# One core, a four-layer stack: ScalarE copies the retention's eight rotated projections out of PSUM, VectorE rotates the copies

## The chip, the cores and the metric

The kernel runs on one core of a Trainium2 chip. The time is device microseconds of one execution, and a kernel is judged by the median of its runs.

## What is computed

Four layers over 512 positions of width 1024. The first two are hybrid layers: retention, multiscale pooling, neighbourhood attention and memory attention side by side, gated and merged, then a feed-forward part. The other two are attention layers and are not touched. What the change touches is the start of the retention in a hybrid layer: queries and keys are projected, and rotated by position.

```python
def rotary(t, pos):
    half = t.shape[-1] // 2
    inv = ROPE_THETA ** (-jnp.arange(half, dtype=jnp.float32) / half)
    ang = pos[:, None] * inv[None, :]
    cos, sin = jnp.cos(ang), jnp.sin(ang)
    tf = t.astype(jnp.float32)
    t1, t2 = tf[..., :half], tf[..., half:]
    return jnp.concatenate([t1 * cos - t2 * sin, t1 * sin + t2 * cos], axis=-1).astype(t.dtype)

def hybrid_layer(x, mem, ...):
    h = rms_norm(x, norm_mix_g)
    proj = h @ w_in
    rq, rk, rv, rg, pv, nq, nk, nv, mq = jnp.split(proj, 9, axis=-1)
    rq_h = rotary(split_heads(rq, RET_HEADS), pos) * (HEAD_DIM ** -0.5)
    rk_h = rotary(split_heads(rk, RET_HEADS), pos)
```

There are four heads of 64, which the kernel takes as two pairs. So a layer has four rotated projections (queries and keys of two pairs), and the two hybrid layers have eight.

## The kernel before

**Tiling.** Everything is held transposed: 128 features on the partitions, 512 positions along the free axis. Weights stream from memory in chunks of 128x1024, one chunk for each 128 output features. GpSimd (POOL) splits every chunk into a rounded half `w_hi` (two TENSOR_SCALAR of 128x512, line 663) and the remainder `w_lo` (four TENSOR_TENSOR of 128x256, line 668); it starts on a chunk when TensorE has given one back (`cdone`), and four split chunks are held. A projection (`linear`, whose matmuls are recorded at line 722) is 24 matmuls of 128x512: eight tiles of the input, three products of halves each.

**Banks.** Projections and transposes go into a ring of four PSUM banks `pa`, taken in the order of the program: item i may start when item i-4 has been read, which its reader tells through the semaphore `pa_done` (`release` in the code). Attention scores go into a ring of two banks, `pd`.

**The order of the work.** Each engine runs its own program in order, and the order around the change is written out by hand: `front` (line 334) is a list of ten steps. In step s every engine does its part of the scores ("S") and of the normalisation ("N") of two attention tiles, then the pieces listed for that step, then the transposes ("T") of the two tiles before and the products with the values ("O") of the two before those. The steps that matter here:

```python
        [(RET, 0, "Cq"), (RET, 0, "Ck"), (na, 1, "Nk")],
        [(RET, 0, "Cg"), (RET, 0, "X"), (RET, 1, "D")],
        [(RET, 1, "X"), (RET, 1, "Cq"), (RET, 1, "Ck")],
        [(na, 1, "Cv")],
        [(na, 1, "Tv"), (RET, 1, "Cg")],
```

These are steps 2 to 6. `Cq` and `Ck` are the projections of a pair's queries and keys; I call the two of step 2 the **first pair** and the two of step 4 the **second pair**. `Nk` is a root mean square norm of other keys: TensorE sums squares into a bank (line 824), ScalarE makes the root, and VectorE reads that bank once more (`rope<-pa,rope`), which frees it. `Cg`, `X` and `D` are a gate's projection and decay tables. `Cv` projects the values of the neighbourhood attention; VectorE multiplies them out of their bank into a buffer (`rooted`, recorded as `work<-pa,rx`), and `Tv` transposes that buffer on TensorE (line 957), which therefore waits for VectorE there.

**The rotation.** `roped` (line 1990) is seven VectorE instructions for each projection. The first multiplies the bank by the cosines into `t`. Four more, of 32 partitions each, multiply the partner half of each head, read from the bank at the other 32 partitions, by the signed sines; the last of these releases the bank. Then come one addition within `t` and one multiplication by the row norms `rx` into the buffer `qk` that the retention reads. In a trace the first five are `t<-pa,rope` (recorded at line 204), the others `t<-t` and `qk<-t,rx` (line 196). ScalarE has nothing to do with these projections.

Of the kernel before, what the change touches and what calls it, by code (L numbers as in the profile page):

```python
# [11 lines left out]
ALU = mybir.AluOpType  # L12
# [3 lines left out]
P = 128  # L16
# [426 lines left out]
def build(nc, dram):  # L443
    ctx = ExitStack()
    with ctx:
        def sb(name, shape, dt=F32):
            return ctx.enter_context(nc.sbuf_tensor(name, shape, dt))

        def sem(name):
            return ctx.enter_context(nc.semaphore(name))  # L450
# [13 lines left out]
        rx = sb("rx", [P, S])  # L464
        pair2 = sb("pair2", [P, 2, S])
        qs = sb("qs", [P, 2, S])
        t = sb("t", [P, 2, S])
# [8 lines left out]
        rope = sb("rope", [P, 4, S])  # L476
# [11 lines left out]
        band, band_keys, band_values = mrg[:, 5, 0:2 * P], mrg[:, 6], mrg[:, 7]  # L488
# [11 lines left out]
        rooted_turns = sq  # L500
# [5 lines left out]
        turned = work[:, 7]  # L506
# [21 lines left out]
        cdone = sem("cdone")  # L528
# [6 lines left out]
        pa_done = [sem(f"pa_done{b}") for b in range(RA)]  # L535
        pd_full, pd_done = sem("pd_full"), sem("pd_done")
        sq_full, sq_used = sem("sq_full"), sem("sq_used")
        qk_full = sem("qk_full")
# [37 lines left out]
        def wait_read(eng, n, i):  # L576

            b, count = n.bank(i)
            eng.wait_ge(pa_done[b], count)
# [744 lines left out]
        def _(act):  # L1324
            n = Counts()
# [29 lines left out]
            def square(src, width=S):  # L1355
                i = n.take("sq_used")
                act.wait_ge(sq_used, n.free("sq_used", i, 2))
                f(sq[:, i % 2, 0:width], src, ACT.Square).then_inc(sq_full, 1)
# [63 lines left out]
            n.latents = {}  # L1422
            n.rooted = []
            n.columns = []

            def swap_columns(ahead, tiles):

                c = n.n["cdone"] + ahead
                n.columns.append(c)
                act.wait_ge(wsplit, n.at("wsplit", c))  # L1430
                for w in (w_hi, w_lo):
                    part = w[:, c % RW].rearrange("p (k n) -> p k n", n=P)[:, 0:tiles]
                    for to, at in ((96, 80), (112, 64)):
                        ins = f(part[:, :, to:to + 16], part[:, :, at:at + 16].bitcast(F32), ACT.Copy)
                ins.then_inc(columns_full, 1)
# [11 lines left out]
            def not_here():  # L1447

                n.take("cdone")
                return n.take("pa_done")  # L1450
# [15 lines left out]
            def piece(ph, p, what):  # L1466
                if what in ("Cq", "Ck"):
                    if (ph.kind, p, what) == ("na", 0, "Cq"):
                        n.unsquared = not_here()
                    elif ph.kind in ("na", "mem"):  # L1470
                        wait_read(act, n, not_here())
                        square(qbuf[:, ph.q_slot(p, 0)] if what == "Cq" else kbuf[:, ph.k_slot(p, 0)])
                    else:
                        not_here()
                        n.take("turned")
# [43 lines left out]
                elif what == "Tv":  # L1519
                    at = (p % 2) * 1024  # L1520
# [21 lines left out]
                elif what == "U":  # L1542
                    if p:
                        n.take("cdone")
                    for i in (2 * p, 2 * p + 1):
                        at = vbuf[:, i * 512:i * 512 + 512]
# [21 lines left out]
            def attend(ph):  # L1568
                for what in ph.pieces():
                    piece(ph, 0, what)  # L1570
                run(schedule(ph))

            def run(steps):
                banks = 0
                for what, ph, p, a in steps:
                    tiles = len(ph.tiles)
                    if what == "piece":
                        if a == "Tv" and ph.kind == "dil" and p >= 2:

                            act.wait_ge(pv_done, n.at("pv_done", n.first_pv + tiles * (p - 1) - 1))  # L1580
                        if a == "Cm" and p >= 2:

                            act.wait_ge(m_full, n.at("m_full", n.first_m + tiles * (p - 1) - 1))
                        piece(ph, p, a)
                        continue
# [52 lines left out]
            def beside_ret(what, p):  # L1638
                if what in ("Z", "X"):
                    piece(RET, p, what)  # L1640
                elif what == "Es":
                    act.wait_ge(pv_done, n.at("pv_done", n.ret_end[p]))
                    square(po[p][:, :])
                    head_root(None)
                elif what == "E":
                    hi_t(b_hi[:, p])
# [186 lines left out]
            swa, mla = Phase("swa", 4, 0), Phase("mla", 4, 4)  # L1833
# [37 lines left out]
        def _(dve):  # L1871
            n = Counts()
            v = InOrder(dve, n, nc)

            def chain(ins):
                ins.then_inc(dc, 1)
                dve.wait_ge(dc, n.at("dc", n.take("dc")))
# [97 lines left out]
            def rooted(dst, grouped=False, scale=None):  # L1975

                n.take("cdone")
                dve.wait_ge(cdone, n.last("cdone"))
                i = n.take("pa_done")
                src, root = pa[i % RA][:, :], rx[:, :]  # L1980
                if grouped:
                    src, root = by_column_group(src), by_column_group(root)
                    dst = dst.rearrange("p (g r c) -> p g r c", r=ROWS, c=GC)
                if scale is None:
                    ins = v.tensor_tensor(dst, src, root, ALU.mult)
                else:
                    ins = v.scalar_tensor_tensor(dst, src, scale, root, ALU.mult, ALU.mult)
                ins.release(pa_done, i)

            def roped(out, scale=1.0, with_root=True, parts=pair2, turns=rope):  # L1990

                n.take("qk_full")
                n.take("cdone")
                dve.wait_ge(cdone, n.last("cdone"))
                i = n.take("pa_done")
                chain(v.scalar_tensor_tensor(parts[:, 0], pa[i % RA][:, :], scale, turns[:, 0], ALU.mult, ALU.mult))
                for at in range(0, P, 32):
                    rows, other = slice(at, at + 32), slice(at ^ 32, (at ^ 32) + 32)
                    ins = v.scalar_tensor_tensor(parts[rows, 1], pa[i % RA][other, :], scale, turns[rows, 1], ALU.mult,
                                                 ALU.mult)  # L2000
                ins.release(pa_done, i)
                if not with_root:
                    return v.tensor_tensor(out, parts[:, 0], parts[:, 1], ALU.add)
                chain(v.tensor_tensor(parts[:, 0], parts[:, 0], parts[:, 1], ALU.add))
                return v.tensor_tensor(out, parts[:, 0], rx[:, :], ALU.mult)

            def roped_columns(out, rows, scale=1.0):

# [29 lines left out]
            def piece(ph, p, what):  # L2038
                if what in ("Cq", "Ck"):
                    if ph.kind in ("na", "mem"):  # L2040
                        rooted(qbuf[:, ph.q_slot(p, 0)] if what == "Cq" else kbuf[:, ph.k_slot(p, 0)],
                               ph.kind == "na")
                    else:
                        out = qbuf[:, ph.q_slot(p, 0)] if what == "Cq" else kbuf[:, ph.k_slot(p, 0)]
                        roped(out, 0.125 if what == "Cq" and ph.kind in ("dil", "swa") else 1.0, ph.kind == "ret",
                              t if ph.kind == "ret" else pair2, rooted_turns if ph.kind == "swa" else rope)\
                            .then_inc(qk_full, 1)
                elif what == "Ws":
                    pass
                elif what == "Cv":  # L2050
# [41 lines left out]
                elif what == "Kr":  # L2092
                    n.take("cdone")
                    dve.wait_ge(cdone, n.last("cdone"))
                    rows = slice(HD, 96)
# [6 lines left out]
                elif what in ("NQ", "NV"):  # L2102
                    if what == "NV" or p == 0:
                        wait_root()
                    if what == "NQ":
                        tiles, r, up, out = range(p, min(p + 1, 3)), latent_root[0], 4, (h_lo, h_hi)
                        before = n.latent
                    else:
                        tiles, r, up, out = range(3, 5), latent_root[1], 3, (b_lo, b_hi)
# [32 lines left out]
            def attend(ph):  # L2142
                for what in ph.pieces():
                    piece(ph, 0, what)
                run(schedule(ph))

            def run(steps):
                gs = {}
                for what, ph, p, a in steps:
                    if what == "piece":  # L2150
                        piece(ph, p, a)
                        continue
# [385 lines left out]
            swa, mla = Phase("swa", 4, 0), Phase("mla", 4, 4)  # L2538
            for k in range(2):
                chain(v.tensor_tensor(rooted_turns[:, k], rope[:, k], rx[:, :], ALU.mult))  # L2540
            roped(band_keys, 1.0, False, turns=rooted_turns).then_inc(qk_full, 1)
            piece(swa, 0, "Cq")
            piece(swa, 0, "Cv")
            piece(LAT, 3, "L")
# [227 lines left out]
```

## Time and profile before

| | us |
|---|---|
| median of three runs | 3034.93 |
| lowest and highest of them | 3034.58, 3039.91 |
| the profiled execution | 3031.36 |
| its span from the first to the last instruction | 3029.6 |

In the profiled execution an engine is called busy while an instruction of it runs; a wait is told with the engine and the line that waited, and the instruction whose end it waited for. The timeline's times are microseconds from the start of the span. The retention's rotations lie between 90 and 128 us in the first layer and between 895 and 932 us in the second.

### The profile page before, as it was taken

To read this page: it belongs to the slowest core of one execution; us is meant where nothing else is said; L and a number is where in the kernel's file an instruction comes from. 1 tells how busy PE (TensorE), PEld (TensorE's weight loads), DVE (VectorE), ACT (ScalarE), POOL (GpSimd) and SP (SyncE) were. 2 spreads that over 40 slices of the span, in tenths; PEclk is the share of its full clock that TensorE was granted. 3 is DMA by queue.
4 is the path that set the end of the run, shared out by engine and by line. 5 is a ranking of instruction groups with operands and counts; after the bars stand their busy time and mean duration, and the time that the engine had idled before them with its cause. 6 is when DMAs were issued, how large, how long until landed. Compare 5 with 4: busy or idle time off the path is not lost.

```text
span 3029.6 us, 43192 instructions
## 1 busy us (share of the span) xinstructions
PE 2962.4 (98%) x13980; PEld 2379.6 (79%) x13980; DVE 1330.6 (44%) x2190; ACT 682.6 (23%) x1366; POOL 2168.2 (72%) x3010
## 2 busy tenths in 40 slices
PE   9999999999999999999999999999999999999998
PEld 7768888888877688788887777788887777788886
DVE  6753243122565533443345765422236775431223
ACT  5321111010234211210102543310012333310101
POOL 8557777787965577787888655587777446777875
PEclk9999999999999999999999999999999999999999
DMA  5222223222332122322224322122222112222222
GB/s 188 68 71 91 98 92 112 97 97 97 108 121 71 67 95 96 113 96 95 97 97 137 110 75 67 56 98 97 97 98 98 63 63 84 91 91 97 97 97 90
DMA packets 80902, 285.78 MB, mean 94 GB/s; under 512 B 8720, under 2 KB 9616, under 8 KB 79472
## 3 DMA queue, kind: packets, MB, share of 16 engines
q1 hardware_dynamic: 76432, 266.65, 26.3%
q10 hardware_dynamic: 4320, 17.11, 1.6%
q8 instruction: 97, 1.59, 0.2%
q14 instruction: 53, 0.43, 0.0%
HBM read 279.20 MB, written 4.33 MB: 94 GB/s over the span
## 4 chain that ended last, share of the span: by engine, by line
PE 87%; DVE 8%; ACT 3%; issue 1%; POOL 0%; DVEq 0%; DMA 0%; ACTq 0%; SPq 0%; POOLq 0%
PE pa L722 40%; PE pd L722 38%; PE pd L1011 2%; PE po L1052 1%; ACT work L192 1%; PE pa L777 1%; PE pa L1023 1%; DVE t L204 1%; DVE work L200 1%; DVE h_lo L204 1%; DVE x_res L196 1%; DVE po L196 1%; ACT h_hi L192 1%; PE pd L1074 1%; DVE pair L204 1%
## 5 line engine op out<-in xcount | busy, mean ns | idle before, releaser
L668 POOL TENSOR_TENSOR w_lo<-w_raw,w_hi 128x256 fp32r<-128x256 f32 x2004 | 1539.6, 800 | 41.8
L663 POOL TENSOR_SCALAR w_hi<-w_raw 128x512 fp32r<-128x512 f32 x1002 | 630.4, 648 | 792.4 <-PE pa L722 443.7
L722 PE MATMUL pa<-h_hi,w_hi 128*128 128x512 f32 (+1 forms) x1912 | 755.3, 395 | 8.1 <-DVE t L204 4.4
L722 PE MATMUL pa<-h_hi,w_lo 128*128 128x512 f32 (+1 forms) x1912 | 742.9, 389 | 0.0
L722 PE MATMUL pa<-h_lo,w_hi 128*128 128x512 f32 (+1 forms) x1912 | 742.8, 388 | 0.0
L722 PEld LDWEIGHTS pa<-h_hi,w_hi 128*128 128x128 f32 x1912 | 360.3, 188 | 110.0 <-issue 28.8
L722 PEld LDWEIGHTS pa<-h_hi,w_lo 128*128 128x128 f32 x1912 | 360.1, 188 | 75.1
L722 PEld LDWEIGHTS pa<-h_lo,w_hi 128*128 128x128 f32 x1912 | 360.5, 189 | 73.3 <-issue 1.9
L722 PE MATMUL pd<-b_hi,w_hi 128*128 128x512 f32 x992 | 390.6, 394 | 13.4 <-DVE x_res L196 7.8
L722 PE MATMUL pd<-b_hi,w_lo 128*128 128x512 f32 x992 | 386.4, 390 | 0.0
L722 PE MATMUL pd<-b_lo,w_hi 128*128 128x512 f32 x992 | 386.3, 389 | 0.0
L192 ACT ACTIVATE work<-work 128x512 f32<-128x512 f32 x152 | 96.2, 633 | 882.0 <-DVE work L196 880.9
L196 DVE TENSOR_TENSOR work<-pa,rx 128x512 f32<-128x512 f32 x169 | 116.9, 692 | 402.7 <-PE pa L722 398.2
L722 PE MATMUL pd<-h_hi,w_hi 128*128 128x512 f32 x704 | 275.5, 391 | 0.0
L722 PE MATMUL pd<-h_hi,w_lo 128*128 128x512 f32 x704 | 273.9, 389 | 0.0
L722 PE MATMUL pd<-h_lo,w_hi 128*128 128x512 f32 x704 | 273.9, 389 | 0.0
L196 DVE TENSOR_TENSOR x_res<-x_res,pd 128x512 f32<-128x512 f32 (+1 forms) x144 | 99.0, 688 | 357.7 <-PE pd L722 354.1
L722 PEld LDWEIGHTS pd<-b_hi,w_hi 128*128 128x128 f32 x992 | 186.1, 188 | 64.5 <-issue 9.9
L196 DVE TENSOR_TENSOR t<-pd,work 128x512 f32<-128x512 f32 x88 | 60.9, 692 | 388.6 <-PE pd L722 388.6
L722 PEld LDWEIGHTS pd<-b_hi,w_lo 128*128 128x128 f32 x992 | 186.2, 188 | 39.2
L722 PEld LDWEIGHTS pd<-b_lo,w_hi 128*128 128x128 f32 x992 | 186.3, 188 | 37.1
L192 ACT ACTIVATE b_hi<-t 128x512 f32 (+1 forms) x94 | 59.5, 633 | 539.5 <-DVE t L196 498.7
(218 smaller groups left out, 3107.6 us busy)
## 6 DMA issues: line engine op xcount, KB each, us to landing
w_raw<-in_w SPq DMA_DIRECT2D x501, 512.0 KB, 3.2
mrg<-in_nabias ACTq DMA_DIRECT2D x2, 2048.0 KB, 11.0
x_res<-in_x SPq DMA_DIRECT2D x8, 256.0 KB, 5.7
mrg<-in_mem ACTq DMA_DIRECT2D x2, 1024.0 KB, 4.8
kept_mem<-m_hi ACTq DMA_DIRECT2D x2, 1024.0 KB, 5.3
out_y<-mrg ACTq DMA_DIRECT2D x8, 256.0 KB, 2.1
mrg<-in_mem SPq DMA_DIRECT2D x1, 1024.0 KB, 8.7
vbuf<-in_count ACTq DMA_DIRECT2D x2, 512.0 KB, 3.4
```

Of the source, the lines that this page charges most:

```text
L192: return Signalled(self.scalar.activation(*args, **kw), self)
L196: return Signalled(self.vector.tensor_tensor(*args), self)
L200: return Signalled(self.vector.tensor_scalar(*args), self)
L204: return Signalled(self.vector.scalar_tensor_tensor(*args), self)
L663: ins = nc.gpsimd.tensor_scalar(w_hi[:, j, half], raw[:, j % RR, half], 1.0, 1.0, ALU.mult, ALU.mult)
L668: ins = nc.gpsimd.tensor_tensor(w_lo[:, j, part], raw[:, j % RR, part], w_hi[:, j, part].bitcast(F32), ALU.subtract)
L722: ins = mm(out, a, b, start=(first and k == 0 and e == 0), stop=(last and k == k_n - 1 and e == 2))
L777: ins = mm(n.value_bank[:, 2 * P * i:2 * P * i + 2 * P], a, weights, start=(c % 2 == 0 and k == 0 and i == 0 and e == 0), stop=(c % 2 == 1 ...
L1011: ins = mm(out, lhs, rhs, start=True, stop=True)
L1023: ins = nc.tensor.transpose(bank[:, to:to + P], pr[:, g % 5, at + k * P:at + k * P + P], ident)
L1052: ins = mm(dst, val, prob, start=first, stop=last)
L1074: mm(bank[:, :], kbuf[r, p, P * kt:P * kt + P], qbuf[r, p], start=True, stop=True)\
```

## The change

ScalarE gets a copy for each of the eight projections: it takes the whole bank into one of the two halves of the buffer `qs` and releases the bank. VectorE waits for the copy instead of for the projection, and its seven instructions read the copy in place of the bank: the first becomes a TENSOR_TENSOR, and the four of 32 partitions take both inputs from the partner's partitions, with the sign turned. From the third copy on, ScalarE first waits until VectorE has rotated the copy of two before. The rest of the diff moves arguments of `roped`, and other kinds of phases keep their rotation.

```diff
@@ ScalarE: piece
                         square(qbuf[:, ph.q_slot(p, 0)] if what == "Cq" else kbuf[:, ph.k_slot(p, 0)])
+                    elif ph.kind == "ret":
+                        n.halves.append(n.take("turned"))
+                        if len(n.halves) > 2:
+                            act.wait_ge(qk_full, n.at("qk_full", n.halves[-3]))
+                        take_a(qs[:, (len(n.halves) - 1) % 2])
                     else:
@@ VectorE: roped
-                if not with_root:
-                    return v.tensor_tensor(out, parts[:, 0], parts[:, 1], ALU.add)
-                chain(v.tensor_tensor(parts[:, 0], parts[:, 0], parts[:, 1], ALU.add))
-                return v.tensor_tensor(out, parts[:, 0], rx[:, :], ALU.mult)
+                return v.tensor_tensor(out, parts[:, 0], parts[:, 1], ALU.add)
+
+            def roped_copy(out):
+
+                n.take("qk_full")
+                n.take("cdone")
+                wait_read(dve, n, n.take("pa_done"))
+                src = qs[:, n.take("copied") % 2]
+                v.tensor_tensor(t[:, 0], src, rope[:, 0], ALU.mult)
+                for at in range(0, P, 32):
+                    rows, other = slice(at, at + 32), slice(at ^ 32, (at ^ 32) + 32)
+                    ins = v.scalar_tensor_tensor(t[rows, 1], src[other], -1.0, rope[other, 1], ALU.mult, ALU.mult)
+                chain(ins)
+                chain(v.tensor_tensor(t[:, 0], t[:, 0], t[:, 1], ALU.add))
+                return v.tensor_tensor(out, t[:, 0], rx[:, :], ALU.mult)
@@ VectorE: piece
+                        if ph.kind == "ret":
+                            ins = roped_copy(out)
+                        else:
+                            ins = roped(out, 0.125 if what == "Cq" else 1.0, rooted_turns if ph.kind == "swa" else rope)
+                        ins.then_inc(qk_full, 1)
```

On VectorE, in step 2, the first rotation before (-) and now (+), behind the normalisation of two tiles (`work<-work,rl`):

```order
 L220 RECIPROCAL rl<-ls 128x2
 L200 TENSOR_SCALAR work<-work,rl 128x256 x2
-L204 SCALAR_TENSOR_TENSOR t<-pa,rope 128x512
-L204 SCALAR_TENSOR_TENSOR t<-pa,rope 32x512 x4
+L196 TENSOR_TENSOR t<-qs,rope 128x512
+L204 SCALAR_TENSOR_TENSOR t<-qs,rope 32x512 x4
 L196 TENSOR_TENSOR t<-t 128x512
 L196 TENSOR_TENSOR qk<-t,rx 128x512
```

The five instructions that read the bank now read the copy; their number and their place in the queue are the same, as in the other rotations.

On ScalarE, in step 2, between the exponentials of two tiles (`work,ls<-pd,nm`) and the root of `Nk` (`pair<-pa,epst`):

```order
 L192 ACTIVATE work<-pa 128x512 x2
 L192 ACTIVATE work,ls<-pd,nm 128x256 x4
+L192 ACTIVATE qs<-pa 128x512 x2
 L192 ACTIVATE pair<-pa,epst 128x512
 L192 ACTIVATE pair<-pair 128x512
```

The first pair's two copies are ahead of the root. On ScalarE again, in step 4, behind the exponential of a decay table (`b_all<-b_all`) and ahead of the copies of transposed tiles (`work<-pa`):

```order
 L192 ACTIVATE work,ls<-work,nm 128x256 x4
 L192 ACTIVATE b_all<-b_all 128x896
+L192 ACTIVATE qs<-pa 128x512 x2
 L192 ACTIVATE work<-pa 128x512 x2
 L192 ACTIVATE work,ls<-work,nm 128x256 x4
```

The second pair's copies stand behind the decay table; nothing else is moved on any engine.

## Rows read from the trace of the kernel before

**Rows 1.** The page, busy us of each engine, with its share of the span:
```profile
PE 2962.4 (98%) x13980; PEld 2379.6 (79%) x13980; DVE 1330.6 (44%) x2190; ACT 682.6 (23%) x1366; POOL 2168.2 (72%) x3010
```
**Rows 2.** Waits of PE, whole span: us in total, times, longest:
```profile
PE pa L957 <- DVE work L196: 6.2, 3, 5.0
PE pa L1023 <- DVE t L204: 4.8, 2, 2.6
PE pa L722 <- DVE t L204: 4.4, 2, 2.7
```
**Rows 3.** Timeline of PE, second layer: start, us, instruction, idle before and releaser:
```profile
898.85 0.66 PE L1023 MATMUL pa<-mats,work 128*128 128x128 f32 x4 [2.59 <-DVE t L204]
...
904.31 0.79 PE L722 MATMUL pa<-h_hi,w_hi 128*128 128x512 f32 x1 [2.73 <-DVE t L204]
...
937.51 0.98 PE L957 MATMUL pa<-mats,work 128*128 128x128 f32 x7 [0.34 <-DVE work L196]
```
**Rows 4.** Timeline of PE, first layer:
```profile
93.89 0.66 PE L1023 MATMUL pa<-mats,work 128*128 128x128 f32 x4 [2.17 <-DVE t L204]
...
99.43 0.79 PE L722 MATMUL pa<-h_hi,w_hi 128*128 128x512 f32 x1 [1.63 <-DVE t L204]
...
133.53 0.98 PE L957 MATMUL pa<-mats,work 128*128 128x128 f32 x7
```
**Rows 5.** Busy by stretch: PE, PEld, DVE, ACT, POOL, granted clock (PEclk), DMA, GB/s:
```profile
95.60:105.80 10.20, 8.57 (x26) 6.22 (x25) 8.83 (x15) 2.79 (x9) 0.00 (x0) 0.52 0.16 53
...
904.50:908.00 3.50, 3.50 (x10) 2.73 (x11) 3.14 (x5) 0.00 (x0) 0.00 (x0) 0.56 0.00 0
```
**Rows 6.** All waits of DVE from 895 to 937 us, second layer:
```profile
DVE rl L220 <- ACT work L192: 1.3, 5, 0.4
DVE work L216 <- DVE nm L216: 0.5, 2, 0.3
DVE work L216 <- DVE b_lo L196: 0.2, 1, 0.2
```
**Rows 7.** Waits of DVE from 90 to 133 us, first layer, those that lead to PE:
```profile
DVE b_all L196 <- PE pa L722: 0.7, 1, 0.7
DVE b_lo L196 <- ACT b_hi L192: 0.5, 1, 0.5
```
**Rows 8.** Timeline of DVE, second pair's first rotation and the values' multiplication, both layers:
```profile
116.98 3.58 DVE L204 SCALAR_TENSOR_TENSOR t<-pa,rope 128x512 f32<-128x512 f32 x5
...
132.34 0.69 DVE L196 TENSOR_TENSOR work<-pa,rx 128x512 f32<-128x512 f32 x1
...
921.36 3.58 DVE L204 SCALAR_TENSOR_TENSOR t<-pa,rope 128x512 f32<-128x512 f32 x5
...
936.77 0.69 DVE L196 TENSOR_TENSOR work<-pa,rx 128x512 f32<-128x512 f32 x1
```
**Rows 9.** Two SBUF inputs on DVE, beside POOL and without (timelines; one group by lines):
```profile
6.81 7.65 DVE L204 SCALAR_TENSOR_TENSOR h_lo<-x_res,par,h_hi 128x512 fp32r<-128x512 f32 x7 [1.30 <-ACT h_hi L192]
...
6.58 4.16 POOL L668 TENSOR_TENSOR w_lo<-w_raw,w_hi 128x256 fp32r<-128x256 f32 x4
...
3020.81 5.48 DVE L204 SCALAR_TENSOR_TENSOR mrg<-x_res,par,rx 128x512 f32<-128x512 f32 x7
...
L196 DVE TENSOR_TENSOR t<-t,rx 128x512 f32<-128x512 f32 x88 | 91.7, 1042 | 9.6 <-DVE t L196 0.7
```
**Rows 10.** Timeline of POOL, the split that the second pair's keys release, first layer:
```profile
122.23 1.20 POOL L663 TENSOR_SCALAR w_hi<-w_raw 128x512 fp32r<-128x512 f32 x2 [1.32 <-PE pa L722]
123.51 2.80 POOL L668 TENSOR_TENSOR w_lo<-w_raw,w_hi 128x256 fp32r<-128x256 f32 x4
```
**Rows 11.** ACT: copies out of PSUM (by lines); the decay table of step 4 (timelines):
```profile
L192 ACT ACTIVATE vbuf<-pa 128x512 f32<-128x512 f32 x20 | 12.0, 599 | 16.8 <-PE pa L957 15.0
...
116.04 0.95 ACT L192 ACTIVATE b_all<-b_all 128x896 f32<-128x896 f32 x1
...
920.05 0.95 ACT L192 ACTIVATE b_all<-b_all 128x896 f32<-128x896 f32 x1
```

More of the change, by code:

```diff
@@ L1424, in _ @@
             n.columns = []
+            n.halves = []
             def swap_columns(ahead, tiles):
@@ L1988, in rooted, with roped @@
                 ins.release(pa_done, i)
-            def roped(out, scale=1.0, with_root=True, parts=pair2, turns=rope):
+            def roped(out, scale=1.0, turns=rope, parts=pair2):
                 n.take("qk_full")
@@ L2044, in piece @@
                         out = qbuf[:, ph.q_slot(p, 0)] if what == "Cq" else kbuf[:, ph.k_slot(p, 0)]
-                        roped(out, 0.125 if what == "Cq" and ph.kind in ("dil", "swa") else 1.0, ph.kind == "ret",
-                              t if ph.kind == "ret" else pair2, rooted_turns if ph.kind == "swa" else rope)\
-                            .then_inc(qk_full, 1)
+                        if ph.kind == "ret":
[3 more added lines that the diff above has]
+                        ins.then_inc(qk_full, 1)
                 elif what == "Ws":
@@ L2540, in _ @@
                 chain(v.tensor_tensor(rooted_turns[:, k], rope[:, k], rx[:, :], ALU.mult))
-            roped(band_keys, 1.0, False, turns=rooted_turns).then_inc(qk_full, 1)
+            roped(band_keys, 1.0, rooted_turns).then_inc(qk_full, 1)
             piece(swa, 0, "Cq")
```

## The prediction

> **What bounds the kernel now.** I read the busy shares first: TensorE (PE) is busy 98% of the span [rows 1], so a change gains only where PE stands still or runs slowly, and loses wherever it makes PE stand longer. The list of PE's waits names VectorE's rotations four times: 4.8 us before transposes and 4.4 us before a projection [rows 2]. PE's timelines show them. In the second layer PE stands 2.59 and then 2.73 us [rows 3], in the first 2.17 and 1.63 [rows 4], 9.1 us in all; both times it waits for a bank of the first pair, which VectorE frees only with the fifth instruction of a rotation. The view by stretches shows the clock that follows: 10.2 us at a mean granted clock of 0.52 in the first layer and 3.5 us at 0.56 in the second [rows 5], that is, about half of full speed, the lower level of 1.2 GHz in place of 2.4, each time behind two stops of PE close together. Of the 10.2 us some 1.6 are the stop itself, so running slowly costs (10.2 - 1.6) x 0.48 = 4.1 and 3.5 x 0.44 = 1.5 us. The four waits and their slow stretches are worth 9.1 + 5.6 = 14.7 us. That is all the change can save directly.
>
> Then I ask what ends last behind it, and read VectorE's own waits. From 895 to 937 us in the second layer they come to 2.0 us, short turns with ScalarE and with itself, and not one is for PE [rows 6]. So from its first rotation to the values' multiplication in step 5, at 936.77 us [rows 8], VectorE's queue runs on its own, and PE already waits for that multiplication: 0.34 us before the transposes of line 957 [rows 3]. In the first layer VectorE waits 0.7 us for PE and 0.5 us for a ScalarE copy behind PE [rows 7]; its multiplication ends at 132.34 + 0.69 = 133.03, and PE transposes at 133.53 without a wait [rows 4, 8]. The second layer's end of multiplication to start of transposes is 0.05 us, so the slack here is 0.45 us. These transposes are the place that decides: **nothing that PE gains before them lasts, unless VectorE gets there earlier too.**
>
> **The change part by part.**
>
> *Banks are freed by ScalarE.* Eight copies of 128x512 at 0.60 us [rows 11]. The first pair's banks come free when their projection is done and copied, before VectorE has begun to read the second, so the four waits of [rows 3, 4] end. PE, however, soon wants the bank of `Nk`, which VectorE still frees behind both rotations. I expect most of the standing time to move there, and to the transposes of line 957. Saved: 0 us at the end, by the paragraph above.
>
> *What stands behind the copies.* ScalarE is 23% busy [rows 1]. In step 2 the root of `Nk` stands behind them, and VectorE wants it only after two rotations, at least 2 x 3.58 us later: 0. The wait for the copy of two before is for a rotation a step earlier: 0. In step 4 the copy of the second pair's queries stands behind the decay table, which ends at 116.99 and 921.00 us [rows 11]; with 0.60 the copy is there at 117.6 and 921.6, where VectorE began at 116.98 and 921.36 [rows 8]. So VectorE starts 0.6 and 0.3 us late.
>
> *VectorE reads two SBUF buffers.* This is the main term. The five instructions of a rotation take 3.58 us with the bank as one input [rows 8], 0.69 each with the gaps. With both inputs in SBUF and GpSimd silent the price is the same or nearly: seven such instructions with a column operand take 5.48 us, 0.78 each, at the end of the kernel. Beside GpSimd's splits seven of the same shape take 7.65 us, 1.09 each, and GpSimd's four take 4.16 us, 1.04 each [rows 9], against 2.80 alone [rows 10]. A multiplication of `t` by `rx`, with no column operand, has a mean of 1.04 where GpSimd runs [rows 9], against 0.69 with a bank as input [rows 8]. So two SBUF inputs beside GpSimd cost 0.31 to 0.35 us more; I take 0.33. For the four instructions of 32 partitions beside GpSimd no row exists; I bound the surcharge by 0 and 0.35 and take the same 0.33, because their price with a bank is that of the wide one. Bank readers show nothing of it: the rotations at 116.98 and at 921.36 both take 3.58.
>
> How many fall beside GpSimd? A projection's end gives GpSimd a chunk: 1.20 + 2.80 us alone [rows 10], about six times 1.04 = 6.2 us against such a VectorE. A pair's two rotations take about 2 x 5.3 us (3.58, two of 0.69, gaps: an estimate from rows 8) and 3.3 more with the surcharge, 14 us. Into them fall two chunks: behind the first pair that of its keys and that of the gate, behind the second pair those of its queries and keys. 12.4 of 14 us: nine in ten. A layer has 20 of these instructions: 20 x 0.9 x 0.33 = 5.9 us (bounds: none, 0; all at 0.35, 7.0). The eight additions and multiplications of a layer had two SBUF inputs before; GpSimd's chunks now last longer beside them: 0 to 8 x 0.33 = 2.6, I take 1.0.
>
> The Trainium skill ("VectorE: DVE Perf Modes", the errata section) gives fewer fixed cycles to an instruction that reads SBUF than to one that reads PSUM, 58 against 120; by that the 20 would be an estimated 20 x 62 / 0.96 GHz = 1.3 us a layer shorter. The trace does not agree: without GpSimd, 0.69 us is the price of both kinds.
>
> *The sum.* VectorE reaches the values' multiplication later by 5.9 + 1.0 + 0.6 = 7.5 us in the first layer, less 1.2 us of waits that end with PE's earlier arrival and 0.45 of slack: 5.9. In the second layer 5.9 + 1.0 + 0.3 = 7.2, with nothing to take off. PE is busy without a gap of weight behind these transposes, so both pass to the end: 13.1 us. PE arrives early and stands several us, in two or three stops, as it did before the slow stretches of [rows 5]; a slow stretch behind the last stop is no longer hidden. Bounds are 0 and 4.9 us for a layer (10.2 x 0.48); I take 1.5, the shorter row. Together 13.1 + 3.0 = **16 us**. Against the profiled execution's 3031.36 that is 3047.4 us; the three runs' median is 3.6 us above it, which would make 3051. I name **3049 us**, +0.46%. With half the instructions beside GpSimd and no slow stretch it is 3038 to 3041, with all bounds at the top 3060.
>
> **Rivals.**
>
> *VectorE's queue stays as long as it was.* If the 32-partition instructions pay nothing, or the chunks fall elsewhere, what is left is the two late copies against 1.65 us in the first layer: 0.3 us at most in the second, up to 1 us gained in the first. Condition: rotations of 3.6 to 4 us. For it: bank readers take 3.58 beside GpSimd. Against it: [rows 9], the same pairing of inputs. 3034 us, no change.
>
> *Faster.* PE keeps the 14.7 us: 3020 us. It decides where VectorE reaches the values' multiplication 5 us or more ahead of today, through rotations shortened by 1 us or more each, or GpSimd's chunks leaving VectorE alone elsewhere. For it: all four waits do end. Against it: the 0.34 us wait, and [rows 6] without a wait for PE.
>
> *Slower still: each instruction waits for a whole one of GpSimd.* A VectorE instruction then waits 2.80 / 4 = 0.70 us in place of 0.33 [rows 10]: 20 x 0.9 x 0.70 = 12.6 us a layer, so 2 x 6.7 more than my sum: 3062 us. Against it: 1.09, not 1.4, in [rows 9]. The Trainium skill ("SBUF — State Buffer", "Who interferes with whom") says just this: the one that comes second "fully blocks" until the first has finished. The trace agrees that the two disturb each other, and not that the price is a whole instruction.
>
> **How the numbers follow.** Contention as summed: 0.70. Whole-instruction blocking: 0.11. Queue as long as before: 0.13. Faster: 0.06. A measurement of this kernel can tell about 0.2%, 6 us, from no change; so slower 0.81, same 0.13, faster 0.06. The range goes from 3036, just above the no-change case, to 3060, the top of the sum's bounds, and leaves out the faster case, most of the no-change case and the worst of the blocking.
>
> **What would show it.** Right: the waits of PE for `t` are gone from lines 1023 and 722; new ones of 3 to 6 us stand before line 1023 for `rope` (the bank of `Nk`), and line 957 waits some us for `work`. The rotations' five instructions take 4.6 to 5.4 us instead of 3.58, GpSimd's four beside them 3.5 us or more, and the granted clock is at half somewhere between 99 and 145 and between 902 and 950 us. Wrong: five instructions in 3.6 us, or line 957 without a wait and earlier than 133.5 and 937.5 us.

## The result and the profile after

| | before | after |
|---|---|---|
| median, us | 3035.24 (4 runs) | 3050.52 (4 runs) |
| lowest to highest | 3034.58 to 3039.91 | 3046.64 to 3053.56 |
| the profiled execution and its span | 3031.36, 3029.6 | 3046.64, 3044.8 |

The change makes the kernel slower: ratio 1.0046, 95% interval 1.0034 to 1.0058, 15.3 us. The prediction had named 3049.

The page, busy time of each engine after; compare [rows 1]:
```profile
PE 2965.9 (97%) x13980; PEld 2383.2 (78%) x13980; DVE 1344.0 (44%) x2190; ACT 687.2 (23%) x1374; POOL 2177.3 (72%) x3010
```
ScalarE has eight instructions and 4.6 us more. VectorE has as many instructions as before, and 13.4 us more: the same work takes it longer. GpSimd has 9.1 us more, and the change does not touch it.

PE's waits after (engine and line that waited, instruction waited for, us in total, times, longest); compare [rows 2]:
```profile
PE pa L1023 <- DVE rope L204: 11.5, 2, 6.7
PE pa L957 <- DVE work L196: 9.5, 4, 5.0
...
PE pd L1011 <- DVE nm L216: 5.5, 2, 2.9
```
The waits for `t` are gone. In their place PE stands 11.5 us for `rope`, the bank of the root norm `Nk`, 5.5 us before the scores of line 1011 for VectorE's maxima, and 3.3 us more before line 957.

Timeline of PE after, first and second layer; compare [rows 3, 4]:
```profile
106.93 1.97 PE L1023 MATMUL pa<-mats,work 128*128 128x128 f32 x8 [6.72 <-DVE rope L204]
...
136.42 1.13 PE L1011 MATMUL pd<-qk 64*128 64x256 f32 x8 [2.88 <-DVE nm L216]
139.37 1.76 PE L957 MATMUL pa<-mats,work 128*128 128x128 f32 x7 [1.82 <-DVE work L196]
...
917.48 1.97 PE L1023 MATMUL pa<-mats,work 128*128 128x128 f32 x8 [4.79 <-DVE rope L204]
...
947.59 1.13 PE L1011 MATMUL pd<-qk 64*128 64x256 f32 x8 [2.59 <-DVE nm L216]
950.54 1.76 PE L957 MATMUL pa<-mats,work 128*128 128x128 f32 x7 [1.82 <-DVE work L196]
```
Line 957 starts 5.84 us later than in [rows 4] and 13.03 later than in [rows 3]. The 1.76 us for seven transposes, 0.98 before, is the lower clock. The view by stretches shows where it fell (columns as in [rows 5]):
```profile
103.70:110.60 6.90, 3.67 (x16) 2.34 (x16) 5.71 (x10) 2.04 (x8) 2.96 (x3) 0.51 0.23 76
137.90:144.70 6.80, 5.33 (x16) 4.53 (x17) 4.95 (x18) 4.58 (x13) 0.00 (x0) 0.50 0.23 78
916.10:922.90 6.80, 5.17 (x22) 3.55 (x24) 5.50 (x12) 3.33 (x10) 2.93 (x3) 0.50 0.24 81
950.20:953.70 3.50, 3.16 (x11) 2.88 (x12) 2.29 (x9) 1.31 (x4) 0.00 (x0) 0.51 0.19 71
```
Each layer has one stretch at half clock around the end of the stop for `rope` and another around line 957. The second has nothing to hide behind: from there PE is the bound.

VectorE's rotations by lines, before (busy us, mean ns of one):
```profile
L204 DVE SCALAR_TENSOR_TENSOR t<-pa,rope 32x512 f32<-32x512 f32 x32 | 22.0, 687 | 1.2
...
L196 DVE TENSOR_TENSOR t<-t 128x512 f32<-128x512 f32 x8 | 6.2, 780 | 0.3
...
L196 DVE TENSOR_TENSOR qk<-t,rx 128x512 f32<-128x512 f32 x8 | 5.9, 735 | 0.8
...
L204 DVE SCALAR_TENSOR_TENSOR t<-pa,rope 128x512 f32<-128x512 f32 x8 | 5.5, 692 | 0.8
```
The same after:
```profile
L204 DVE SCALAR_TENSOR_TENSOR t<-qs,rope 32x512 f32<-32x512 f32 x32 | 29.8, 930 | 0.4
...
L196 DVE TENSOR_TENSOR t<-t 128x512 f32<-128x512 f32 x8 | 7.9, 990 | 0.8
...
L196 DVE TENSOR_TENSOR qk<-t,rx 128x512 f32<-128x512 f32 x8 | 7.6, 946 | 0.8
...
L196 DVE TENSOR_TENSOR t<-qs,rope 128x512 f32<-128x512 f32 x8 | 7.3, 910 | 1.3 <-ACT qs L192 0.7
```
These eight rows hold the loss. The 40 instructions that now read a copy (five of a rotation's seven; the last two read `t`) take 37.1 us in place of 27.5, and the 16 additions and multiplications behind them 15.5 in place of 12.1: 13.0 us more on VectorE, 6.5 a layer.

GpSimd's timeline after shows the other side, two of the splits that lie beside rotations from copies; beside a rotation from a bank its four take 2.80 us [rows 10]:
```profile
92.66 4.47 POOL L668 TENSOR_TENSOR w_lo<-w_raw,w_hi 128x256 fp32r<-128x256 f32 x4
...
125.17 4.48 POOL L668 TENSOR_TENSOR w_lo<-w_raw,w_hi 128x256 fp32r<-128x256 f32 x4
```

### The profile page after: what moved, and what is told of

Same layout as the page of the kernel before. It is cut to its first block, busy times and chain, and to the rows that moved or that the text cites. A ratio compares the mean times of both kernels' runs of the same rounds, so it can differ in the third digit from the quotient of the medians.

```text
span 3044.8 us, 43208 instructions
## 1 busy us (share of the span) xinstructions
PE 2965.9 (97%) x13980; PEld 2383.2 (78%) x13980; DVE 1344.0 (44%) x2190; ACT 687.2 (23%) x1374; POOL 2177.3 (72%) x3010
## 4 chain that ended last, share of the span: by engine, by line
PE 86%; DVE 8%; ACT 3%; issue 1%; POOL 0%; DVEq 0%; DMA 0%; ACTq 0%; SPq 0%; POOLq 0%
PE pa L722 39%; PE pd L722 38%; PE pd L1011 2%; ACT work L192 1%; PE po L1052 1%; PE pa L777 1%; DVE t L204 1%; PE pa L1023 1%; DVE t L196 1%; DVE h_lo L204 1%; DVE x_res L196 1%; DVE work L200 1%; DVE po L196 1%; ACT h_hi L192 1%; PE pd L1074 1%
```

## Experiments

Theory: VectorE's queue ends last at line 957, and it got longer because an instruction with two SBUF inputs is slower beside GpSimd's. Rival: what ScalarE adds costs, by late copies and a further engine in the chain. To compare runs I use the **stretch**: from the start of VectorE's maxima (line 212) ahead of the first rotation to the start of line 957's transposes. Before it is 133.53 - 85.68 = 47.85 us in the first layer and 937.51 - 890.46 = 47.05 in the second; after it is 139.37 - 86.47 = 52.90 and 950.54 - 898.19 = 52.35, 5.05 and 5.30 longer. Where I say that PE is late or early by some time, I compare the start of the same instruction of PE, counted in the program's order, in two traces. Experiments 1 to 4 shared 23 runs of the kernel before (median 3034.43), 5 to 8 shared 33 (3035.25), 9 and 10 shared 21 (3035.64).

**1. The copies are made, the bank is read.** `copy_made` is a new semaphore.
```diff
-                        take_a(qs[:, (len(n.halves) - 1) % 2])
+                        f(qs[:, (len(n.halves) - 1) % 2], pa[i % RA][:, :], ACT.Copy).then_inc(copy_made, 1)
...
-                wait_read(dve, n, n.take("pa_done"))
-                src = qs[:, n.take("copied") % 2]
+                i = n.take("pa_done")
+                dve.wait_ge(copy_made, n.take("copied") + 1)
```


> The eight copies are made as in the change, and VectorE waits for each of them, but then reads the bank with the instructions of the kernel before, and frees it. So the copies and the late starts of step 4 are kept, and the two SBUF inputs are taken away. My theory (two SBUF inputs beside GpSimd are the cost): the five instructions of a rotation take 3.6 us again, GpSimd's four beside them 2.8 us, PE's waits for t are back, and the time is that of the kernel before plus what the late copies of the second pair cost at line 957, 0.3 to 1 us a layer: 3035 to 3037 us, ratio to before 1.000 to 1.001. Rival (the copies, the late starts or the wait for ScalarE are the cost): near the changed kernel, 3048 to 3051 us.

Measured: 3035.9 us, ratio 1.0004 (0.9995 to 1.0013), as my theory had it. Timeline of VectorE, a rotation of the second pair in each layer:
```profile
116.92 3.58 DVE L204 SCALAR_TENSOR_TENSOR t<-pa,rope 128x512 f32<-128x512 f32 x5 [0.87 <-ACT qs L192]
...
921.71 3.58 DVE L204 SCALAR_TENSOR_TENSOR t<-pa,rope 128x512 f32<-128x512 f32 x5
```
VectorE does wait for the copy, 0.87 us, and every rotation takes 3.58 again. The stretches are 133.10 - 85.93 = 47.17 and 938.34 - 889.54 = 48.80, 0.7 shorter and 1.75 longer than before; the second is more than the 1 us a layer that I had allowed, and I did not trace it. The rival falls: eight copies, the waits for them and the late starts together cost 0.04%, by the interval at most 0.13%.

**2. GpSimd held in the first layer.** The first 20 chunks are written out of GpSimd's loop, and two of them wait.
```diff
+HELD = {16: 11, 18: 14}
...
+                    if i * RW + j in HELD:
+                        pool.wait_ge(qk_full, HELD[i * RW + j])
                     split(i, j, False)
```


> The changed kernel, in which GpSimd, in the first layer only, holds two chunks back until the first pair is rotated and two more until the second pair is rotated, so that it is silent beside most of these rotations. The second layer is left as the change has it. My theory (contention with GpSimd): in the first layer the five instructions of a rotation take 3.4 to 3.8 us in place of 4.3 to 5.5, line 957 stands where it stood before within 1 us, the 5 us lost there and about 2 us of slow clock come back, and the time is 3043 to 3046 us, ratio to before 1.003; the second layer's rotations stay at 3.5 to 5.2 us. If PE then waits for a chunk held too long, less comes back. Rival (reading two SBUF buffers is slow in itself, or the late starts cost): the first layer's rotations stay long, and the time at 3050 us, 1.005.

Measured: 3044.63 us, 1.0032 (1.0022 to 1.0042), within the range that I named. Timeline of VectorE, the second pair's first rotation with GpSimd silent, and the same rotation in the second layer with GpSimd running:
```profile
117.47 0.69 DVE L196 TENSOR_TENSOR t<-qs,rope 128x512 f32<-128x512 f32 x1 [0.87 <-ACT qs L192]
118.17 2.77 DVE L204 SCALAR_TENSOR_TENSOR t<-qs,rope 32x512 f32<-32x512 f32 x4
...
927.05 0.97 DVE L196 TENSOR_TENSOR t<-qs,rope 128x512 f32<-128x512 f32 x1 [0.17 <-ACT qs L192]
928.04 4.31 DVE L204 SCALAR_TENSOR_TENSOR t<-qs,rope 32x512 f32<-32x512 f32 x4
```
One program, the same instruction on the same buffers: 0.69 us each in the first layer, and so in all four rotations there, 0.97 and 4.31 / 4 = 1.08 in the second layer's rows. Reading SBUF is not slow; GpSimd beside it makes it so. Timeline of PE in this kernel:
```profile
102.64 1.09 PE L1029 MATMUL pa<-mats,work 128*128 128x128 f32 x8 [2.18 <-DVE rope L204]
...
133.71 1.75 PE L963 MATMUL pa<-mats,work 128*128 128x128 f32 x7 [2.75 <-DVE work L196]
...
946.10 1.76 PE L963 MATMUL pa<-mats,work 128*128 128x128 f32 x7 [1.81 <-DVE work L196]
```
(Lines stand six lower here: 963 is 957.) The first layer's stretch is 133.71 - 86.12 = 47.59, the second's 946.10 - 893.00 = 53.10. This layer shows more than the cost. Its two stops for `t` are gone and reading the copies costs no more than reading the bank, and PE's stretch is still only 0.26 us shorter than in the kernel before: PE stands 2.18 us for `rope` and, where it comes early, 2.75 us for `work`. So the early banks by themselves were worth nothing there. The 2 us of slow clock that I had expected back did not come back either: behind line 957 of the first layer the view by stretches still shows half clock, and PE, 0.18 us late at that line, is 2.8 us late 5 us further on:
```profile
132.50:139.30 6.80, 5.59 (x17) 4.72 (x18) 5.28 (x17) 3.88 (x11) 6.63 (x11) 0.50 0.46 155
```

**3 and 4. One pair copied, the other rotated from its banks.** In experiment 4 the 0 is a 1.
```diff
-                    elif ph.kind == "ret":
+                    elif ph.kind == "ret" and p == 0:
...
-                            ins = roped_copy(out)
+                            ins = roped_copy(out) if p == 0 else roped_bank(out)
```


> Only the first pair's projections are copied and rotated from the copy; the second pair is rotated from its banks as before. PE's waits for t are gone as in the change, since all of them were for the first pair's banks. My theory: ten of the twenty SBUF-reading instructions of a layer are left, so 3.0 us a layer beside GpSimd, 0.5 for the additions, less up to 1.65 us of waits and slack in the first layer: about 1.9 and 3.5 us at line 957, with 0 to 1.5 us a layer of slow clock: 3040 to 3043 us, ratio 1.002. Rival (the late copies of the second pair behind the decay table are what costs): no loss here, 3034 to 3036 us, 1.000; by the same rival the gain of the four waits could even show, 3030 us.

> Only the second pair's projections are copied; the first pair is rotated from its banks as before, so PE's four waits for t and the slow clock behind them are back. My theory: 3.0 us a layer for ten instructions, 0.5 for the additions, 0.6 and 0.3 for the late copies behind the decay table, less up to 1.65 us in the first layer: about 2.5 and 3.8 us at line 957, 3041 to 3043 us, ratio 1.002. Rival (the late copies cost, not the SBUF inputs): the whole loss, 3048 to 3051 us, 1.005.

Measured: first pair 3043.39 us, 1.0025 (1.0013 to 1.0036); second pair 3047.35, 1.0040 (1.0027 to 1.0053). The first is just above what I expected, the second 4 us above it and near the rival's figure. By the total alone the rival would have experiment 4, so the stretches are needed. PE's timeline, first pair only:
```profile
135.95 0.98 PE L957 MATMUL pa<-mats,work 128*128 128x128 f32 x7 [1.05 <-DVE work L196]
...
943.49 0.98 PE L957 MATMUL pa<-mats,work 128*128 128x128 f32 x7 [2.46 <-DVE work L196]
```
PE's timeline, second pair only:
```profile
138.01 1.76 PE L957 MATMUL pa<-mats,work 128*128 128x128 f32 x7 [1.57 <-DVE work L196]
...
947.52 1.76 PE L957 MATMUL pa<-mats,work 128*128 128x128 f32 x7 [0.87 <-DVE work L196]
```
The stretches are longer by 1.7 and 3.9 us with the first pair copied (135.95 - 86.38, 943.49 - 892.57) and by 2.9 and 4.1 with the second (138.01 - 87.24, 947.52 - 896.34). I had named 1.9 and 3.5, and 2.5 and 3.8: the loss up to line 957 is near what the contention should cost. What I left out of experiment 4 is the clock behind it. The view by stretches of experiment 4, behind line 957 in both layers, and in a later stage that no kernel here touches:
```profile
135.10:142.00 6.90, 5.33 (x21) 4.10 (x18) 5.38 (x18) 4.74 (x15) 0.92 (x2) 0.51 0.21 76
...
944.10:950.90 6.80, 5.46 (x20) 4.26 (x21) 4.81 (x18) 4.28 (x13) 0.99 (x2) 0.50 0.22 81
1613.10:1616.50 3.40, 3.40 (x8) 2.72 (x9) 2.19 (x3) 1.47 (x3) 3.32 (x5) 0.50 0.45 154
```
This kernel has the stops of before for `t` and those of the change at lines 1011 and 957, so each layer again has a stretch at half clock around line 957 (the 1.76 us in its row; with the first pair alone it is 0.98 in both layers). Of the 15.6 us by which experiment 4's span is longer than that of before, 1.6 lie ahead of the first stretch, 2.9 and 4.1 in the two, 1.4 between them and 5.6 behind. Of the 5.6, PE loses 1.6 directly behind line 957, and 1.6 each around 1613 and 1924 us, where the granted clock is 0.50 and the kernel before has 1.00 in the same stage. No edit touches these two stages. That shows where the missing time lies, not all of its cause: all five executions of this kernel lie within 0.9 us of each other, so I can't call these two stretches chance, and why they come here is open.

**5 to 8. The order of the steps.** If VectorE's place at line 957 decides, moving a rotation behind the values' projection must help, without any copy. Experiment 5:
```diff
-        [(RET, 0, "Cq"), (RET, 0, "Ck"), (na, 1, "Nk")],
-        [(RET, 0, "Cg"), (RET, 0, "X"), (RET, 1, "D")],
-        [(RET, 1, "X"), (RET, 1, "Cq"), (RET, 1, "Ck")],
-        [(na, 1, "Cv")],
+        [(RET, 0, "Cg"), (RET, 0, "Cq"), (na, 1, "Nk")],
+        [(RET, 0, "Ck"), (RET, 0, "X"), (RET, 1, "D")],
+        [(RET, 1, "X"), (RET, 1, "Cq"), (na, 1, "Cv")],
+        [(RET, 1, "Ck")],
```
Experiment 6 has `Cq`, `Nk` in step 2 and `Ck`, `Cg`, `X`, `D` in step 3; experiment 7 is 6 with the first pair copied; experiment 8 has `Cq`, `Nk`, `Ck` in step 2 and step 3 as before. Steps 4 and 5 are those of experiment 5 in all, and the list by which chunks are streamed follows the order.

> No copies: the kernel before with its rotations spread out by the order of the steps. The gate's projection comes ahead of the first pair's queries, the first pair's keys move from step 2 to step 3, the values' projection moves from step 5 to step 4 ahead of the second pair's keys, and these go to step 5; the chunks are streamed in that order. VectorE's instructions and their prices are those of before. My theory: the loss at the transposes of line 957 and the four stops of PE have one root, VectorE's queue of two rotations in a row ahead of what PE wants; with one rotation (5.2 us) fewer ahead of the values' multiplication VectorE reaches it earlier, and of the 9.1 us of stops and up to 5.6 us of slow clock a part lasts: 3024 to 3032 us, ratio 0.997 to 0.999. Rival (the stops only move to another bank or to the next step, as in the changed kernel): 3033 to 3037 us, 1.000.

> No copies: as the spread order, but the gate's projection stays behind the first pair's keys, in step 3. The first pair's two rotations then lie one behind the other again for PE, with the root norm and a step's softmax between them. My theory: less is gained, since the keys' bank is still freed behind VectorE's whole queue of step 2: 3030 to 3036 us, ratio 0.999 to 1.001. Rival (only the values' projection ahead of the second pair's keys matters): the same time as the spread order, both below 3032 us.

> The less spread order, and the first pair copied by ScalarE and rotated from the copies; the second pair is rotated from its banks. Ten instructions of a layer read two SBUF buffers, and the first pair's banks come free at once. If the copies are useful where VectorE has time to spare, PE keeps what it gains by the early banks, and the time is at or below that of the less spread order without copies, 3027 to 3033 us. If the contention with GpSimd still ends last (my theory of the changed kernel taken alone), it is 3 to 7 us above that kernel.

> No copies: in step 2 the root norm goes between the first pair's queries and keys, in step 4 the values' projection goes between the second pair's queries and keys, whose projection moves to step 5. The bank of the root norm is then freed behind one rotation in place of two. My theory: PE's stop before line 1023 of step 2 gets shorter and line 957 does not wait: 3027 to 3034 us, ratio 0.998 to 1.000. Rival (PE then stops for the keys' bank, read a norm later): 3035 us or more.

| experiment | copies | median, us | ratio to before | interval |
|---|---|---|---|---|
| 5 | none | 3032.86 | 0.9991 | 0.9982 to 1.0000 |
| 6 | none | 3037.11 | 1.0006 | 0.9997 to 1.0015 |
| 7 | first pair | 3033.93 | 0.9993 | 0.9984 to 1.0002 |
| 8 | none | 3031.93 | 0.9990 | 0.9981 to 0.9999 |

Against the named ranges 8 holds; 5 and 7 lie just above theirs, and 6 misses. PE's timeline in experiment 8:
```profile
95.50 1.11 PE L1023 MATMUL pa<-mats,work 128*128 128x128 f32 x4 [3.36 <-DVE t L204]
...
132.17 0.66 PE L957 MATMUL pa<-mats,work 128*128 128x128 f32 x4
133.41 0.55 PE L957 MATMUL pa<-mats,work 128*128 128x128 f32 x3 [0.58 <-DVE t L204]
```
Line 957 no longer waits for `work`, and the stretch is 132.17 - 87.20 = 44.97, 2.9 us shorter. The stop before line 1023, which should have become shorter, is longer here than the 2.17 us before. By the ratios this kernel is 0.56% faster than the changed one, some 17 us, and 0.1% faster than the one before, with an interval that just leaves out 1. Its median is the lowest of the study, but 5 and 7 are not told from it: at 962 us, behind both layers, PE is 1.4 us early in experiment 8, 2.0 in 5 and 1.8 in 7, and what the profiled executions differ by beyond that comes from later stages. The gain is less than I expected of experiment 5, because a rotation still holds a bank that PE wants, now at another place, in experiment 5 for 3.15 us in step 5:
```profile
121.66 0.74 PE L722 MATMUL pa<-h_hi,w_hi 128*128 128x512 f32 x1 [3.15 <-DVE t L204]
...
131.87 1.34 PE L957 MATMUL pa<-mats,work 128*128 128x128 f32 x7
```
Experiment 6 gained nothing: line 957 does not wait there either, but PE stands 3.96 and 4.14 us for the first pair's bank ahead of the keys' projection, where experiment 5, with the gate's projection in between, stands 0.95 and 0.86; each long stop has 6.8 us at half clock around its end, and at 962 us PE is 2.3 us late. So an earlier VectorE at line 957 alone does not make a gain. But 7 against 6 is new: copying the first pair takes 3.2 us off the median (the intervals just overlap), and the stop of 3.96 becomes one of 1.44. With the second pair's keys behind the values, no wait of PE at line 957 is for `work`, and the early banks count. The copies are also cheaper here: in this order only 6 of the 20 instructions that read one are slowed by GpSimd (over 0.75 us), in the changed kernel 25 of 40.

**9 and 10. Copies in the better orders.** Experiment 9 is 5 with only the second pair's queries copied, aimed at its 3.15 us stop; experiment 10 is 6 with all four copied.

> The spread order, and of the four projections only the second pair's queries are copied by ScalarE. In the spread order without copies PE's largest stop in each layer is 3.15 us in step 5, before the second pair's keys, for the bank of these queries, which VectorE frees 3.6 us into its rotation; the values' multiplication is ready there 8 us before line 957. My theory: a copy helps where VectorE isn't what ends last; the stop of 3.15 us goes, VectorE is 5 x 0.33 = 1.7 us later, which the 8 us hide, and the time falls by 3 to 6 us against the spread order: 3027 to 3031 us, ratio to before 0.997 to 0.9985. Rival (what PE gains there moves to the next wait, for the keys' rotation or for the copies behind line 957): 3032 to 3035 us, 0.999 to 1.000.

> The less spread order with all four projections copied, so that nothing but the second pair's two copies is added to the kernel with the first pair copied. The second pair's queries are rotated ahead of the values' multiplication, its keys behind it. My theory: VectorE gets longer by 5 to 10 SBUF-reading instructions at 0.33 us and two late starts a layer, 2 to 4 us, part of which PE's freer banks give back: 3033 to 3040 us, ratio 1.000 to 1.0015, far less than the 1.0046 of the changed kernel, since less of VectorE's queue stands ahead of line 957. Rival (copying costs what it costs, wherever the pieces stand): 15 us above the less spread order without copies, 3050 us.

Measured: experiment 9 3036.87 us, 1.0004 (0.9995 to 1.0013), no gain; experiment 10 3040.01, 1.0013 (1.0004 to 1.0022), at the top of its range. PE's timeline in experiment 9:
```profile
127.16 0.66 PE L957 MATMUL pa<-mats,work 128*128 128x128 f32 x4
132.28 0.55 PE L957 MATMUL pa<-mats,work 128*128 128x128 f32 x3 [4.46 <-DVE t L204]
```
The 3.15 us stop went, as meant, and came back larger one step later, before the second bank of the transposes, held by the next rotation. My theory of this run fell. The rival named the right wait, and the time is above even its 3035. In experiment 10 the chain goes through ScalarE, here its timeline:
```profile
137.81 0.51 ACT L192 ACTIVATE work<-work,nm 128x256 f32<-128x256 f32 x1 [5.72 <-DVEq L180]
...
140.18 1.18 ACT L192 ACTIVATE vbuf<-pa 128x512 f32<-128x512 f32 x2
```
ScalarE waits 5.72 us for VectorE's scores, which stand behind the keys' rotation, and only then copies the transposed values, for whose bank PE stands 3.90 us. By the ratios all four copies cost 0.07% against the same order without them, which the intervals do not tell from nothing, in place of 0.46%. Two things differ, and no run separates them: what stands behind the rotations, and how many of them meet a split. VectorE's 40 instructions take 32.9 us here (27.3 and 5.6), against 37.1 in the changed kernel and 27.5 from the banks.

## Why the prediction was right

**What bounds.** Right: nothing that PE gains before line 957 lasts unless VectorE gets there earlier. Experiment 2's first layer is that sentence alone, with the stops for `t` and the contention both gone and 0.26 us gained up to line 957. Experiments 5 and 8, in which VectorE is there earlier, gain some 0.1%; experiment 6 shows that this is needed and not enough.

**The main term.** Forecast 20 x 0.9 x 0.33 = 5.9 us a layer. Measured 9.6 us for two layers, 4.8. Two errors cancel in part. Of the 40 instructions 25 took 0.98 to 1.13 us, the four of 32 partitions like the wide one, and the other 15 took 0.68 to 0.73. So the share that met GpSimd was 25 of 40 and not nine in ten, and the surcharge where they met was 9.6 / 25 = 0.38 and not 0.33. The additions and multiplications took 1.7 us a layer more, where I had 1.0. Together 6.5 against 6.9.

**Late copies.** VectorE waits 0.16 and 0.50 us for the second pair's queries; forecast 0.6 and 0.3.

**At line 957.** Forecast 5.9 and 7.2, measured 5.05 and 5.30. The one step that failed in mechanism is "nothing to take off" in the second layer. There the first pair's rotations and the root norm, from the first rotation to the next maxima, took 13.06 us before (895.21 to 908.27) and 15.85 after (902.70 to 918.55), and the second pair's rotations 10.39 (921.36 to 931.75) and 14.33 (931.15 to 945.48): 6.7 us more, near the 7.2. But the rest of the stretch became 1.4 us shorter. I had granted such a relief to the first layer alone. VectorE's timelines show where it lies: the splits now come at other times, and VectorE's other SBUF work meets fewer of them. The two normalisations ahead of the values' multiplication, before and after:
```profile
934.22 0.98 DVE L200 TENSOR_SCALAR work<-work,rl 128x256 f32<-128x256 f32 x2
935.58 1.09 DVE L200 TENSOR_SCALAR work<-work,rl 128x256 f32<-128x256 f32 x2
...
947.94 0.62 DVE L200 TENSOR_SCALAR work<-work,rl 128x256 f32<-128x256 f32 x2
949.07 0.61 DVE L200 TENSOR_SCALAR work<-work,rl 128x256 f32<-128x256 f32 x2
```
All such normalisations and the decay table (`b_all`) in the second stretch took 9.8 us before and 7.8 after, 1.9 less; the wait for the copy takes 0.5 back, and that is the 1.4.

**The clock.** Forecast 1.5 us a layer. The delay grows from 5.84 us at line 957 to 7.73 where the second layer's stretch begins, 1.9, and from 13.03 to 15.2 at the end, 2.2: 4.1 in place of 3.0. Not all of this is the clock behind line 957. There PE loses 2.5 us within 5 us in the first layer and 1.5 in the second, 4.0 together; some 0.6 is given back before the second layer's stretch, and 0.7 comes in later stages that the change does not touch. The prediction also put each slow stretch behind two stops; in the first layer it begins by 95.6 us [rows 5], behind the first stop, while the second ends at 99.43 [rows 4]. The stop for `rope` was 6.72 us, above the 3 to 6 named, and the one before line 1011 was not named at all.

**The sum.** 0.8 us is there before the first touched instruction; 0.8 + 5.05 + 1.9 + 5.3 + 2.2 = 15.2, the spans' difference. I had 13.1 + 3.0: line 957 too dear by 2.75, the clock too cheap by 1.1, and 0.8 at the start that the edit does not explain (in the other ten traces this start lies between 0.1 us earlier and 1.6 later than before). That the total comes within 1 us of the forecast is luck, since these errors nearly cancel; the mechanism is not.

**The rivals.** The queue that stays as long as it was: excluded by the rows of VectorE. Faster: its condition was that VectorE reach line 957 5 us earlier; not even experiment 2 does. Whole-instruction blocking: excluded by 0.98 to 1.13 us, against 0.69 + 0.70 = 1.39. On this the Trainium skill ("SBUF — State Buffer", "Who interferes with whom") says that a VectorE instruction with two SBUF inputs contends with a GpSimd instruction that reads SBUF, and that one with at most one such input does not, outside the two-port modes. The runs agree: 0.69 to 1.04 and more in the second layer of experiment 2, and 3.58 or 3.59 for five in every rotation from a bank, though 29 of the 40 bank readers of the kernel before lay beside GpSimd for over half of their time. The same page says of the shared ports that the second instruction "fully blocks" until the first is done; here both engines were slowed by about half, and the price was not a whole instruction of the other engine.

## What to carry to other kernels

Copying a bank out early is not free for the engine that then reads the copy: where GpSimd's SBUF work met them, VectorE's instructions with two SBUF inputs took 0.98 to 1.13 us, some half as long again, while one with a bank as input stayed at 0.69 us. Before freeing a bank for TensorE, ask which wait TensorE meets next and which engine ends it; in the changed kernel it was the engine whose work got longer, and the freed banks were worth nothing. Two of the three orders without copies that put a rotation behind the work that TensorE waits for took some 0.1% off, where the eight copies in the old order cost 0.46%; copies helped only once, in such an order (experiment 7 against 6).

## What was not expected

- GpSimd stood 17.3 us in experiment 2, and PE waited for none of its chunks; the splits have more room than the layer's order suggests:
```profile
127.93 1.20 POOL L664 TENSOR_SCALAR w_hi<-w_raw 128x512 fp32r<-128x512 f32 x2 [17.34 <-DVE qk L196]
129.22 2.87 POOL L669 TENSOR_TENSOR w_lo<-w_raw,w_hi 128x256 fp32r<-128x256 f32 x4
```
- A stretch of 3.4 us at a granted clock of 0.50 stood at 1613 us in experiment 4, in a stage that no edit touches; in the kernel before the view of the same times shows 1.00. Stretches at the lower clock differ between executions of one kernel too: of the 33 runs of the kernel before in experiments 5 to 8, the 11 with a mean granted clock of 0.996 took 3032.2 to 3035.7 us and the 10 with 0.994 took 3034.7 to 3042.3. So a profile of one execution, compared with another, can be off by some us through them alone. The medians are the measure, the profile gives the places.
